# Recurrent tiles as two 64x64 blocks stacked on the partitions

### What is the reference?

```python
def step(S, inp):
    r_t, w_t, k_t, v_t, kk_t, a_t = inp
    sa = jnp.einsum('bhvk,bhk->bhv', S, -kk_t)
    S = (S * w_t[:, :, None, :] + sa[..., None] * (kk_t * a_t)[:, :, None, :]
         + v_t[..., None] * k_t[:, :, None, :])
    return S, jnp.einsum('bhvk,bhk->bhv', S, r_t)
S, ys = lax.scan(step, S0, xs)
```

### What was edited?

The two diagonal blocks of every score, mask and inverse are kept as 64 columns, with the first chunk on partitions 0 to 63 and the second on 64 to 127. Each product of a head becomes two products of 64 rows and 64 columns of the array, in its two diagonal quarters. VectorE's and GpSimd's tiles of four heads hold 256 elements per partition in place of 512; the scores of two heads fit one bank, so four masking instructions take the place of eight. The products of the state in `outputs` move into `chain`.

```diff
-    same = (t // CH) == (s // CH)
+    inner, other = t % CH, np.arange(CH)[None, :]
     parts = {}
     parts["ident"] = (t == s)
-    strict_up = same & (t < s)
-    incl_up = same & (t <= s)
-    parts["mask4"] = np.concatenate([strict_up, incl_up, strict_up, incl_up], 1)
-
-    def level(l):
+    parts["mask8"] = np.concatenate([inner < other, inner <= other] * 4, 1)
+
+    def level(l, t, s):
...
-        msk = sb("msk", [P, 8, 4, P])
-        X = sb("X", [P, 2, HP, P])
-        XT = sb("XT", [P, 2, HP, P])
-        T1 = m.share[:, 4 * D:4 * D + 2 * HP * P].rearrange("p (q i t) -> p q i t", q=2, i=HP)
+        scores = sb("scores", [P, 8 * 4 * P])
+        msk = scores[:, 0:8 * 4 * CH].rearrange("p (a x t) -> p a x t", a=8, x=4)
+        X = sb("X", [P, 2, HP, CH])
+        XT = sb("XT", [P, 2, HP, CH])
+        T1 = m.share[:, 4 * D:4 * D + 2 * HP * CH].rearrange("p (q i t) -> p q i t", q=2, i=HP)
...
                 for i in range(HP):
-                    if i == 1 and ti:
+                    if i == 2 and ti:
                         pe.wait_ge(s_yc, ti)
-                    if i >= 2:
-                        pe.wait_ge(s_Am, 8 * ti + 2 * i - 2)
-                    for w, src in enumerate((m.bt, m.kt)):
+                    for v, src in enumerate((m.bt, m.kt)):
                         for q in range(2):
                             rows = slice(q * DH, (q + 1) * DH)
-                            mm = pe.matmul(ps[0:n, 4 + i % 2 * 2 + q, w * 2 * n:(w + 1) * 2 * n].rearrange("s (x t) -> s x t", x=2),
-                                           src[rows, i, span], m.ar[rows, i, :, span], start=True, stop=True)
-                            if w:
+                            at = (i % 2 * 4 + 2 * v) * w
+                            for r in halves:
+                                here = shifted(r, p0)
+                                mm = pe.matmul(ps[r, 4 + i // 2 * 2 + q, at:at + 2 * w].rearrange("s (x t) -> s x t", x=2),
+                                               src[rows, i, here], m.ar[rows, i, :, here], start=True, stop=True)
+                            if v and i % 2:
                                 mm.then_inc(s_A, 1)
-                pe.wait_ge(s_Am, 8 * ti + 6)
+                pe.wait_ge(s_Am, 4 * ti + 1)
...
-                            mm = pe.matmul(ps[0:n, 2 + q, i * n:(i + 1) * n], msk[0:n, 4 * q + i, 0, 0:n], X[0:n, q, i, 0:n],
+                            for r in halves:
+                                mm = pe.matmul(ps[r, 2 + q, i * w:(i + 1) * w], msk[r, 4 * q + i, 0, 0:w], X[r, q, i, 0:w],
+                                               start=True, stop=True)
...
-                                pe.matmul(ps[0:n, 4 + q, i * n:(i + 1) * n], XT[0:n, q, i, 0:n], T1[0:n, q, i, 0:n],
-                                          start=True, stop=True)
-                            mm = pe.matmul(ps[0:n, 6 + q, i * n:(i + 1) * n], T1[0:n, q, i, 0:n], XT[0:n, q, i, 0:n],
-                                           start=True, stop=True)
+                                for r in halves:
+                                    pe.matmul(ps[r, 4 + q, i * w:(i + 1) * w], XT[r, q, i, 0:w], T1[r, q, i, 0:w],
+                                              start=True, stop=True)
+                            for r in halves:
+                                mm = pe.matmul(ps[r, 6 + q, i * w:(i + 1) * w], T1[r, q, i, 0:w], XT[r, q, i, 0:w],
+                                               start=True, stop=True)
                         mm.then_inc(s_XX, 1)
...
+                        if ch == 1:
+                            state_outputs(ti, ch)
...
+                        if ch == 0:
+                            state_outputs(ti, ch)
...
+            def state_outputs(ti, ch):
+
+                p0, k = tiles[ti][0] + ch * CH, 2 * ti - 1 + ch
+                for i in range(HP):
+                    for q in range(2):
+                        rows = slice(q * DH, (q + 1) * DH)
+                        pe.matmul(ps[ch * CH:(ch + 1) * CH, 6 + q, i * DH:(i + 1) * DH], m.ar[rows, i, 1, p0:p0 + CH],
+                                  St[rows, k, i, :], start=(i == 0), stop=False, skip_group_check=True)
...
             def outputs(ti):
                 p0 = tiles[ti][0]
                 state_products(ti - 1, 2)
-
-                for ch in range(2):
-                    k = 2 * ti - 1 + ch
-                    for i in range(HP):
-                        for q in range(2):
-                            rows = slice(q * DH, (q + 1) * DH)
-                            pe.matmul(ps[ch * CH:(ch + 1) * CH, 6 + q, i * DH:(i + 1) * DH],
-                                      m.ar[rows, i, 1, p0 + ch * CH:p0 + (ch + 1) * CH], St[rows, k, i, :],
-                                      start=(i == 0), stop=False, skip_group_check=True)
                 for i in range(HP):
                     for q in range(2):
                         h = 2 * i + q
                         hs = slice(h * DH, (h + 1) * DH)
-                        pe.matmul(ps[:, 6 + q, i * DH:(i + 1) * DH], msk[:, 4 * q + i, 3, :], tok[:, ti % 2, 3, hs],
-                                  start=False, stop=False, skip_group_check=True)
-                        pe.matmul(ps[:, 6 + q, i * DH:(i + 1) * DH], msk[:, 4 * q + i, 1, :], U[:, hs],
-                                  start=False, stop=(i == HP - 1), skip_group_check=True)
+                        for r in halves_of(P):
+                            pe.matmul(ps[r, 6 + q, i * DH:(i + 1) * DH], msk[r, 4 * q + i, 3, :], tok[r, ti % 2, 3, hs],
+                                      start=False, stop=False, skip_group_check=True)
+                        for r in halves_of(P):
+                            pe.matmul(ps[r, 6 + q, i * DH:(i + 1) * DH], msk[r, 4 * q + i, 1, :], U[r, hs],
+                                      start=False, stop=(i == HP - 1), skip_group_check=True)
                 gate(slice(p0, p0 + P), P, 2, 0)
...
-                    pool.tensor_tensor(XT[0:n, q, :, 0:n], msk[0:n, 4 * q:4 * q + 4, 0, 0:n],
-                                       c("firstT")[0:n, 0:n].unsqueeze(1).broadcast_to([n, 4, n]), ALU.mult).then_inc(s_g, 1)
+                    pool.tensor_tensor(XT[0:n, q, :, 0:w], msk[0:n, 4 * q:4 * q + 4, 0, 0:w],
+                                       c("firstT")[0:n, 0:w].unsqueeze(1).broadcast_to([n, 4, w]), ALU.mult).then_inc(s_g, 1)
                     pool.wait_ge(s_g, 2 * ti + q + 1)
-                    pool.tensor_tensor(XT[0:n, q, :, 0:n], XT[0:n, q, :, 0:n],
-                                       c("ident")[0:n, 0:n].unsqueeze(1).broadcast_to([n, 4, n]), ALU.add).then_inc(s_XT0, 1)
+                    pool.tensor_tensor(XT[0:n, q, :, 0:w], XT[0:n, q, :, 0:w],
+                                       c("diag64")[0:n, 0:w].unsqueeze(1).broadcast_to([n, 4, w]), ALU.add).then_inc(s_XT0, 1)
...
+                eight = lambda a: a.rearrange("s (a t) -> s a t", a=8)
+                for at in range(4):
+                    pair, q = at // 2, at % 2
+                    first = 4 * q + 2 * pair
+                    dve.wait_ge(s_A, 4 * ti + at + 1)
+                    dve.tensor_tensor(msk[0:n, first:first + 2, :, 0:w].rearrange("s a x t -> s (a x) t"),
+                                      eight(ps[0:n, 4 + 2 * pair + q, 0:8 * w]), eight(c("mask8")[0:n])[:, :, 0:w], ALU.mult).then_inc(s_Am, 1)
...
-                    link(dve.tensor_tensor(X[0:n, q, :, 0:n], ps[0:n, 4 * q, 0:4 * n].rearrange("s (x t) -> s x t", x=4),
-                                           four(c("first")[0:n, 0:n]), ALU.mult))
-                    link(dve.tensor_tensor(X[0:n, q, :, 0:n], X[0:n, q, :, 0:n], four(c("ident")[0:n, 0:n]), ALU.add), s_X)
+                    link(dve.tensor_tensor(X[0:n, q, :, 0:w], ps[0:n, 4 * q, 0:4 * w].rearrange("s (x t) -> s x t", x=4),
+                                           four(c("first")[0:n, 0:w]), ALU.mult))
+                    link(dve.tensor_tensor(X[0:n, q, :, 0:w], X[0:n, q, :, 0:w], four(c("diag64")[0:n, 0:w]), ALU.add), s_X)
...
-                        link(dve.tensor_tensor(T1[0:n, q, :, 0:n], ps[0:n, 2 + q, 0:4 * n].rearrange("s (x t) -> s x t", x=4),
-                                               four(c(f"lev{lev}")[0:n, 0:n]), ALU.mult), s_Tc)
+                        link(dve.tensor_tensor(T1[0:n, q, :, 0:w], ps[0:n, 2 + q, 0:4 * w].rearrange("s (x t) -> s x t", x=4),
+                                               four(c(f"lev{lev}")[0:n, 0:w]), ALU.mult), s_Tc)
...
-                            dve.tensor_tensor(X[0:n, q, :, 0:n], ps[0:n, 4 + q, 0:4 * n].rearrange("s (x t) -> s x t", x=4),
-                                              X[0:n, q, :, 0:n], ALU.add)
-                        link(dve.tensor_tensor(XT[0:n, q, :, 0:n], ps[0:n, 6 + q, 0:4 * n].rearrange("s (x t) -> s x t", x=4),
-                                               XT[0:n, q, :, 0:n], ALU.add), s_X)
```

(75 more changed lines are left out.)

### What does the profiler show before the change?

The page is one execution under the profiler, slowest core; times in us unless marked ns, Lnnn a source line. Parts: engine busy times, 40 slices in busy tenths (PEclk is TensorE's granted clock), DMA queues, the critical chain, the costliest instruction groups (busy, mean ns, idle before and its releaser), DMA issues.

```text
span 2042.0 us, 21391 instructions
## 1 busy us (share of the span) xinstructions
PE 1734.7 (85%) x6682; PEld 930.8 (46%) x6682; DVE 1449.5 (71%) x3139; ACT 815.5 (40%) x2300; POOL 942.3 (46%) x825
## 2 busy tenths in 40 slices
PE   7996867887787788999788899889899978899786
PEld 5862336667663433446333344434444633336231
DVE  2778635566557688785888778687878688786765
ACT  0121223242322345544454555444554544444442
POOL 3887624555630344444444443344444444444452
PEclk9998967899997899999998999999999999999999
DMA  7453221111215699999999999999999999999996
GB/s 259 159 186 123 63 83 47 53 59 56 63 32 209 281 394 418 414 417 408 400 409 413 396 411 418 404 411 410 405 384 419 404 421 407 421 409 390 422 407 279
DMA packets 103327, 620.95 MB, mean 304 GB/s; under 512 B 12100, under 2 KB 15556, under 8 KB 36272
## 3 DMA queue, kind: packets, MB, share of 16 engines
q0 software_dynamic: 85792, 580.97, 71.1%
q1 hardware_dynamic: 17424, 38.63, 5.2%
HBM read 613.89 MB, written 5.59 MB: 303 GB/s over the span
## 4 chain that ended last, share of the span: by engine, by line
PE 29%; DMA 18%; DVE 14%; ACT 3%; issue 2%; POOL 0%; POOLq 0%; ACTq 0%; DVEq 0%
PE ps L1718 21%; DMA p_ring<-in_peer_uv_dram,p_idx 18%; DVE p_ring L1955 5%; PE ps L1665 4%; PE ps L1641 2%; ACT L1828 1%; ACT p_dg L1834 1%; PE ps L1611 1%; DVE p_work L1929 1%; DVE p_ia L1930 1%; DVE share L1874 1%; DVE p_work L1927 1%; ACT p_wgt L1830 1%; DMA p_ring<-in_peer_uv_dram,p_idr 1%; DVE share L1878 1%
## 5 line engine op out<-in xcount | busy, mean ns | idle before, releaser
L1718 PE MATMUL ps<-p_ring,p_dg 128*128 128x512 f32 x2048 | 971.2, 628 | 155.5 <-ACT p_dg L1834 148.3
L1551 POOL DMA_INDIRECT p_ring<-in_peer_uv_dram,p_idx x512 | 585.1, 1143 | 808.7 <-PE ps L1718 699.9
L1955 DVE CUSTOM_DVE_ANT_0 p_ring<-p_ring,share 128x1024 f32<-128x1024 f32 x512 | 616.5, 1225 | 273.7 <-DMA p_ring<-in_peer_uv_dram,p_idx 269.6
L1718 PEld LDWEIGHTS ps<-p_ring,p_dg 128*128 128x128 f32 x2048 | 397.0, 200 | 692.5 <-issue 433.3
L1828 ACT ACTIVATE p_gel<-p_dot 128x1 f32<-128x1 f32 x512 | 103.2, 202 | 583.5 <-DVE p_dot L1955 582.4
L1834 ACT ACTIVATE p_dg<-table_long,p_wgt 128x128 f32<-128x128 f32 x512 | 205.7, 402 | 16.7
L1830 ACT ACTIVATE p_wgt<-p_gel,p_gate 128x1 f32<-128x1 f32 x512 | 150.8, 295 | 16.6
L275 PE MATMUL ps<-xT,w_ring 128*128 128x268 f32 x448 | 105.7, 400 | 10.5 <-DMA xT<-in_xT_dram 6.4
L1120 POOL TENSOR_TENSOR w_out<-w_out,share 128x512 f32<-128x512 f32 x56 | 71.7, 1280 | 92.4 <-ACT share L1020 91.3
L300 PE MATMUL ps<-w_ring,xT 128*128 128x512 f32 (+1 forms) x224 | 104.9, 624 | 3.8 <-ACT kv L402 3.8
L275 PEld LDWEIGHTS ps<-xT,w_ring 128*128 128x128 f32 x448 | 87.7, 196 | 28.5 <-issue 6.4
(11 more groups left out here) (401 smaller groups left out, 2048.7 us busy)
## 6 DMA issues: line engine op xcount, KB each, us to landing
w_ring<-in_w_in_dram SPq DMA_DIRECT2D x5, 2048.0 KB, 9.0
p_ring<-in_peer_uv_dram,p_idx POOLq DMA_INDIRECT x512, 10.2
w_out<-in_w_out_dram SPq DMA_DIRECT2D x2, 2048.0 KB, 10.9
wq<-in_pk_wq_dram SPq DMA_DIRECT2D x1, 4096.0 KB, 13.6
xT<-in_xT_dram SPq DMA_DIRECT2D x4, 536.0 KB, 6.4
kv<-in_w_in_dram SPq DMA_DIRECT2D x1, 2048.0 KB, 12.5
w_out<-q_rows POOLq DMA_DIRECT2D x8, 256.0 KB, 3.7
share<-in_x_tok_dram SPq DMA_DIRECT2D x4, 512.0 KB
```

Of the source, the lines that this page charges most:

```text
L1551: pool.indirect_dma_start(out=dst, out_offset=None, in_=io[table], in_offset=bass.IndirectOffsetOnAxis(ap=at, axis=0)).then_inc(s_to, 16)
L1718: mm = pe.matmul(acc[:, a, :], dg[:, j % DG, :], Vr[:, j % R, a * 512:(a + 1) * 512], start=(at == 0), stop=(at == SLOTS - 1), skip_group_ ...
L1955: dve.tensor_tensor_reduce(Ur[:, r, :], Ur[:, r, :], x, 1.0, 0.0, ALU.mult, ALU.add, dot[:, j % RC:j % RC + 1]).then_inc(s_dot, 1)
```

### How long did it take before?

| What | us |
|---|---|
| time, median of 3 (lowest to highest) | 2048.37 (2047.53 to 2058.13) |
| span of the profiled execution | 2042.0 |
| first and last copy of `U0` (L1188, end of `prepare`), one per tile | 308.8 and 593.2 |
| PE, DVE, ACT, POOL busy in the whole span | 1734.7, 1449.5, 815.5, 942.3 |

### What was expected?

It took a chain between TensorE and VectorE, at its start also GpSimd, as the bound; 5 + 4 + 3 + 1 = 13 us per tile, 52 for four, less 4, gave 2048 - 48 = 2000 us, range 1972 to 2028.

### Did it help?

Change in run time: -3.5%.

The changed kernel takes 1980.43 us (median of 4 runs, 1978.41 to 1982.64); the kernel before took 2053.25 us in the same comparison (2047.53 to 2068.01). The ratio is 0.965, with a 95% interval of 0.9605 to 0.9695. The profiled execution spans 1976.3 us in place of 2042.0.

What follows compares the result with a forecast made beforehand.

Steps and rivals of the forecast that it cites:

- No engine full in a tile: In a full tile of 71 us, a chain going back and forth between TensorE and VectorE, at its start GpSimd, bounds it.
- The TensorE term: Pairs of 64x64 products cost about 0.14 us in place of 0.22: 3 us per tile on the chain.
- VectorE, 5 us per tile: Half-width instructions and four fewer score masks: about 11 us less VectorE work per tile, half of it on the chain.
- GpSimd, 4 us per tile: Half-wide passes before the second head group's first product, and fewer masks, give about 4 us per tile.
- State products: State products moved into the chain's waits: 1 us per tile.
- Page work: ScalarE's and GpSimd's page work comes up against the shorter tile: 4 us taken off the gain.
- The way to slower: TensorE, with fewer columns and more gaps, is granted its low clock, ending near 2070 us; chance of slower 0.06.

### Why was the prediction right, and which term was not?

**The main cause.** The kernel takes 1980 us in place of 2048 to 2053 mainly because TensorE's products in the levels (the five doubling steps of each tile's inverse) cost about half: a pair of 64x64 products in the two diagonal quarters takes 0.117 us, one 128x128 product took 0.22. With each pair multiplied twice (0.233 us), and all else as changed, the kernel took 2028 us, 48 us more, and a level of the first full tile took 6.55 us again, where it had taken 6.62 before the change and 4.21 after. The recurrence (from the first copy of U0 to the last copy of a tile's output, 302.9 us before and 238.2 after) took 275.0 us with the products doubled: 36.8 of the 64.7 us that it had won.

**Direction, time and range.** 2000 us was forecast, with 1972 to 2028; 1980 us was measured. The engines that were to win did win, and all later work did start earlier: what follows the recurrence took 1430.3 us before and 1430.5 after. But of a gain of 48 us forecast, 68 to 73 were measured, and that the sum came this near is partly luck: one term was far too small, two were somewhat too large, and the terms, taken back one by one, overlap.

**No engine full in a tile, but a chain between TensorE and VectorE.** This reading failed where it mattered. Over the tiles it is so (TensorE was busy 239.25 of the 302.9 us of the recurrence before), but in the second to fourth level of the first full tile TensorE was busy 18.18 of 19.85 us, with VectorE at 11.87. A level was bound mostly by TensorE, and its shorter products showed there for the most part: the estimate of 24 products, each 0.105 us shorter, is 2.5 us a level, and doubling the pairs gave back 2.34.

**The TensorE term, 3 us per tile or 12 us in all.** This is the term that was mis-sized, by a factor of three: 36.8 us in the recurrence, 9.2 a tile. (The whole time rose by 48 us; between the two profiled executions, 4.6 us lay ahead of the recurrence and 9.0 behind it, in a part that varied by up to 15.6 us between runs without a change to it.) The price of a pair was read too high (0.14 us from products that shared one column half of the array; 0.117 us in the diagonal quarters), and above all too little of it was put on the chain. A head group of four has in a level 4 products ahead of VectorE's mask and 8 behind it, each now about 0.105 us shorter, 1.26 us; two groups and five levels, less the 8 products that the last level leaves out, make by this estimate 11.8 us of TensorE work per tile, of which only 3 were counted.

**VectorE, 5 us per tile or 20 in all.** The size was about right: with its tiles of the inverse widened back to 512 elements, the kernel took 2003 us, 22 us more, and the recurrence 17.5 us more. But it depends on TensorE: a level grew by 0.92 us with TensorE's products as changed, and by 0.52 with each pair multiplied twice. Taken back one by one, the three engines' terms add up to 66.8 us of the recurrence (36.8, 17.5 and 12.5); taken back together they cost 56.2.

**GpSimd, 4 us per tile or 16 in all.** With its passes widened back the recurrence took 12.5 us more; the fewer masks, which the term includes, were not put back. The term was about right. The kernel took 2003 us, 22 more; the 15.4 us that its profiled execution lost behind the recurrence, in a part that the passes don't touch, are not explained.

**State products, 4 us in all.** Not tried alone. With the three engines back at their old prices and only the rest of the change left in, the recurrence took 294.4 us in place of 302.9: some 8 us for all that the three prices don't cover, the state products among it, and not clear of the noise.

**Page work, 4 us taken off.** It did come up against the shorter tile. In three of the four tiles GpSimd's passes that start the inverse now come right behind page work, in one before. Over the four tiles the first products of the two head groups waited 18.7 us for their start and 17.6 before, although those passes are half as wide. And the norm's instructions now meet page additions: its square (L1263 of the changed kernel) took 1291 ns in the mean and its product with the values (L1276) 1992 ns, where both took 692 ns before, 6.3 us of VectorE time in all (4 x 0.60 and 3 x 1.30). How much of either lies on the chain is not shown, so the 4 us are neither confirmed nor refuted.

**The way to slower, TensorE at its low clock, 2070 us.** It didn't come: in the levels the granted clock was 1.00 before and after, over the whole recurrence 0.91 and 0.88. One other order of the same products brings it: with the halves no longer alternating, so that neighbours lie in one quarter, the granted clock in the levels was 0.50, and the kernel took 2056 us. The 2070 us don't follow from their own terms: 35 us a tile (itself without a row to show it) taken nearly twice would add some 30 us a tile, about 120 us to the 2000.

### What carries over to other kernels?

Before a change is priced, read the busy time of each engine over the stretch that repeats, here one level, and not over the tile: the engine that is nearly full there (here TensorE, 18.18 of 19.85 us) sets what every other saving is worth, and savings on engines that take turns don't add up (66.8 us singly, 56.2 together). Where a block-diagonal product is split into quarters of the array, let the quarters alternate from one product to the next; the same work in the other order gave everything back (2056 us). Where whole times vary by more than a term is worth, compare the stretch that changed. To price an engine's part alone, give it back its old work in the new kernel (a product made twice, a tile written twice) rather than change its order.

### What did the runs show of the hardware that was not expected?

Two 64x64 products in the diagonal quarters overlap almost fully: 0.117 us a pair at a granted clock of 1.00, against 0.22 us for the full product, a factor of 1.9. One quarter after itself, also at 1.00, a pair of the U0 products, which follow the last tile's levels, took about 0.21 us, alternating 0.12. The Trainium skill, "TensorEngine Tiling (Array Packing)", section Key Properties, says that different tiles of the array can load weights and multiply in parallel; the trace agrees, with these numbers.

TensorE can be busy 20.00 of 20 us and be granted 0.50 of its clock: so it was in the levels when neighbouring products lay in one 64x64 quarter. With each pair multiplied twice and the quarters alternating, 20.00 of 20 us went with 1.00 (340 to 360 us in both runs). The busy share alone doesn't tell which clock is granted. Nor does the order: in the run without alternation the U0 products of the last tile, one quarter after itself, had 1.00 (601.36 to 602.86 us). What decides is open.

A VectorE instruction with two inputs in SBUF is held while GpSimd adds a page. The changed kernel's VectorE rows (L1192 between them has one input in SBUF, the other in PSUM), and GpSimd's in the same stretch:

```profile
446.21 1.82 DVE L1263 TENSOR_TENSOR ysq<-ysq 128x512 f32<-128x512 f32 x1
...
450.60 0.42 DVE L1192 TENSOR_TENSOR share<-ps,table_short 128x256 f32<-128x256 f32 x1
...
452.81 2.00 DVE L1276 TENSOR_TENSOR ysq<-tok,rks 128x512 f32<-128x512 f32 x1
```

```profile
446.18 1.28 POOL L1137 TENSOR_TENSOR w_out<-w_out,share 128x512 f32<-128x512 f32 x1
...
450.44 1.27 POOL L1137 TENSOR_TENSOR w_out<-w_out,share 128x512 f32<-128x512 f32 x1 [1.59 <-ACT share L1036]
...
452.96 1.28 POOL L1137 TENSOR_TENSOR w_out<-w_out,share 128x512 f32<-128x512 f32 x1
```

L1263 took 1.82 us, L1276 2.00; each ends about 0.57 us after the addition beside it has ended (447.46 and 454.24), and before the change both took 692 ns in the mean. The other four of these two lines that meet an addition end 0.55 to 0.57 us after it too. L1192 ran wholly within an addition (450.44 to 451.71) and took its usual 0.42 us. The Trainium skill, "SBUF — State Buffer", section "SBUF: two separate sides", describes an exclusive lock on a pair of ports that such instructions share with GpSimd; these rows agree with it in that. It also says that whichever starts first gets the pair, and there the recorded starts don't fit: L1276 starts at 452.81, 0.15 us ahead of the addition at 452.96, and is the one that is held.
